# Hybrid attention and recurrence step: copies of turned scores ahead of the exponentials, and five smaller moves of waits and orders

### What is the reference?

```python
h = x @ w_in            # q | compressed, selected, window k,v | gates | HGRN2 q, f, i, g | merge gates
# per block of 128 queries and per branch (dist: query position - key position)
s = q @ k.T * HEAD_DIM ** -0.5 - slopes * dist
p = exp(s - max(s)) / sum(exp(s - max(s)))      # under the branch's mask
o = p @ v
a = gates[0] * o_compressed + gates[1] * o_selected + gates[2] * o_window
r = HGRN2(h)            # gated linear recurrence: decays exp(cumsum(log f)) per head
m = (sigmoid(g_a) * (a @ w_br_a) + sigmoid(g_r) * (r @ w_br_b)) @ w_out
x1 = LN(alpha * x + m)
y = LN(alpha * x1 + relu(x1 @ w_up) ** 2 @ w_down)
```

### What does the change do?

ScalarE's step j copies the turned tiles of job j first and takes the exponentials of the coming jobs after it. VectorE's step takes one coming maximum, then its copy, then further maxima. The turning of the summed output moves from the end of step 4n+3 to behind the scores of step 4n+4. In the sampled tokens' attention two more key pages (8 and 13) have both their copies on ScalarE. The first head's decay in the recurrence moves between the first and second copy of the unit before it. In the merge a wait for one turned output moves from before the first step into the second, with a wait for another step's copy put before the second product. One job of query staging moves from 8 to 9.

```diff
-        Q_HIGH_JOBS, Q_LOW_JOBS = (4, 6, 7, 8), (5, 7, 9, 11)
+        Q_HIGH_JOBS, Q_LOW_JOBS = (4, 6, 7, 9), (5, 7, 9, 11)
...
-        BOTH_ACT = range(4, 8)
+        BOTH_ACT = (4, 5, 6, 7, 8, 13)
...
                 if j < NJ:
                     for x in range(scored(j - 1) + 1, scored(j) + 1):
                         scores(x)
+                if j % 4 == 0 and j >= 8:
+                    turn_sum(j // 4 - 2)
                 if j < NJ:
                     for gi in range(len(groups(j))):
                         turn(j, gi)
...
                 if j % 4 == 2 and j >= 6:
                     turn_parts(j // 4 - 1)
-                if j % 4 == 3 and j >= 7:
-                    turn_sum(j // 4 - 1)
...
             pe.wait_ge(*copied(wstep(HG - 1, 7)))
-            pe.wait_ge(*copied(wstep(HG - 1, 10)))
             for s in range(NM):
                 i, ci = s // 3, s % 3
                 c0, cn = CHUNKS[ci]
+                if s == 1:
+                    pe.wait_ge(*copied(wstep(HG - 1, 10)))
...
                 for ab, a in enumerate((aM, rT)):
                     out = PS[:, product_bank(s, ab), 0:cn]
+                    if s == 0 and ab:
+                        pe.wait_ge(*copied(wstep(HG - 1, 9)))
...
             for j in range(NJ):
-                for x in range(scored(j - 2) + 1 if j else scored(-1), scored(j - 1) + 1):
-                    exp(x)
                 act.wait_ge(t_ps, first_group[j] + 1)
                 if j >= 3:
                     act.wait_ge(pv_ps, (j - 3) // 2 + 1)
                 n = P * len(groups(j)[0])
                 act.activation(PT[j % 3][:, 0, 0:n], PS[:, 4 + first_group[j] % 2, 0:n], ACT.Copy).then_inc(t_act, 1)
+                for x in range(scored(j - 2) + 1 if j else scored(-1), scored(j - 1) + 1):
+                    exp(x)
...
+            def decay(h):
+                act.wait_ge(hf, h + 1)
+                if h >= 1:
+                    act.wait_ge(hk, h)
+                act.activation(lfb, fT[:, h % 2, 0:SEQ], ACT.Ln).then_inc(hl, 1)
+                act.wait_ge(hs, h + 1)
+                act.activation(lfb, lcb, ACT.Exp, scale=-1.0).then_inc(he, 1)
+                act.wait_ge(he, 2 * h + 1)
+                act.activation(lcb, lcb, ACT.Exp).then_inc(he, 1)
+
             for n in range(U_IB, unit_q(0) + 1):
...
-                unit_copy(n)
+                if n == unit_q(0):
+                    unit_copy(n, (0,))
+                    decay(0)
+                unit_copy(n, (1, 2) if n == unit_q(0) else range(3))
                 split_high(act, n + 2, whH[:, n % 2])
...
-            decay(0)
             for h in range(HG):
...
             for j in range(NJ):
-                for x in range(scored(j - 1) + 1, scored(j) + 1):
+                coming = range(scored(j - 1) + 1, scored(j) + 1)
+                for x in coming[:1]:
                     maxima(x)
                 second(j)
+                for x in coming[1:]:
+                    maxima(x)
```

More of the change, by code:

```diff
@@ L2063, in step_copy @@
                                ).then_inc(w_act, 1)
[L2065 to L2073, removed]
             def rms_factors(h):
```

### What does the profiler show before the change?

How to read it: one execution, slowest core, us unless ns; L and a number is a source line. 1 busy time by engine, 2 the same in 40 slices (tenths; PEclk the granted TensorE clock), 3 DMA queues, 4 the chain that set the end, 5 groups by cost and what they waited for, 6 DMA issues and landing times.

```text
span 2021.5 us, 35967 instructions
## 1 busy us (share of the span) xinstructions
PE 1982.9 (98%) x14875; PEld 1756.5 (87%) x14875; DVE 1282.4 (63%) x2190; ACT 741.5 (37%) x1410; POOL 320.2 (16%) x405
## 2 busy tenths in 40 slices
PE   8999999999999999999999999999999999999998
PEld 8897777769679999998999987898888888888896
DVE  3147777656632676676413337768888888888867
ACT  3227777754322545553212021122222222222223
POOL 0030000011400322321000000021222111232206
PEclk9999999999999999999999999999999999999999
DMA  9423010247652222222111222121112111111112
GB/s 232 131 78 112 12 53 2 95 165 248 248 179 56 51 64 61 60 66 80 42 43 52 78 91 78 36 74 42 53 42 72 44 42 42 53 42 60 45 43 84
DMA packets 140750, 159.25 MB, mean 79 GB/s; under 512 B 25842, under 2 KB 122443, under 8 KB 135724
## 3 DMA queue, kind: packets, MB, share of 16 engines
q1 hardware_dynamic: 132556, 114.18, 18.6%
q0 software_dynamic: 8032, 42.78, 6.8%
HBM read 141.36 MB, written 19.76 MB: 80 GB/s over the span
## 4 chain that ended last, share of the span: by engine, by line
PE 90%; DVE 6%; ACT 2%; issue 1%; DMA 0%; POOL 0%; DVEq 0%; SPq 0%; POOLq 0%; ACTq 0%
PE PS L1041 53%; PE PS L1834 12%; PE PS L1311 3%; PE PS L1291 3%; PE PS L1400 3%; PE PS L1729 2%; PE PS L1257 1%; PE PS L1385 1%; PE PS L1259 1%; DVE arena L3057 1%; PE PS L1638 1%; PE PS L1820 1%; PE PS L1320 1%; PE PS L1513 1%; DVE arena L2744 0%
## 5 line engine op out<-in xcount | busy, mean ns | idle before, releaser
L1041 PE MATMUL PS<-x_low,w_high_mlp 128*128 128x344 f32 x1056 | 337.8, 320 | 0.0
L3057 DVE TENSOR_TENSOR arena<-arena,PS 128x512 f32<-128x512 f32 x336 | 224.7, 686 | 95.8 <-PE PS L1834 89.4
L1041 PE MATMUL PS<-x_high,w_low 128*128 128x344 f32 x768 | 246.2, 321 | 0.0
L1041 PE MATMUL PS<-x_high,w_high_mlp 128*128 128x344 f32 x720 | 231.3, 321 | 0.0
L1041 PEld LDWEIGHTS PS<-x_low,w_high_mlp 128*128 128x128 f32 x1056 | 198.2, 188 | 3.0
L1041 PE MATMUL PS<-x_low,w_high_hgrn 128*128 128x344 f32 x600 | 191.9, 320 | 0.0
L2202 ACT ACTIVATE aT<-PS 128x344 f32<-128x344 f32 x90 | 41.0, 455 | 372.2 <-PE PS L1041 313.3
L1834 PE MATMUL PS<-w_down_parts_high,hidden_parts_high 128*128 128x512 f32 x392 | 155.8, 397 | 0.9
L1834 PE MATMUL PS<-w_down_parts_high,hidden_parts_low 128*128 128x512 f32 x392 | 154.1, 393 | 0.0
L1041 PE MATMUL PS<-x_high_a,w_low 128*128 128x344 f32 x480 | 153.5, 320 | 0.0
L1041 PE MATMUL PS<-x_high_b,w_low 128*128 128x344 f32 x468 | 149.6, 320 | 0.0
(11 more groups left out here) (509 smaller groups left out, 4904.6 us busy)
## 6 DMA issues: line engine op xcount, KB each, us to landing
wring<-in_w_in SPq DMA_DIRECT2D x100, 256.0 KB, 3.3
wring<-in_w_up SPq DMA_DIRECT2D x64, 256.0 KB, 3.2
arena<-in_w_down SPq DMA_DIRECT2D x16, 1024.0 KB, 4.9
arena<-in_x_prompt SPq DMA_DIRECT2D x16, 512.0 KB, 3.7
x_high_kept<-x_high_att SPq DMA_DIRECT2D x1, 4128.0 KB, 13.1
arena<-in_w_out SPq DMA_DIRECT2D x2, 2048.0 KB, 7.7
out<-in_cache_win_kv SPq DMA_DIRECT2D x1, 4088.0 KB
out<-arena SPq DMA_DIRECT2D x7, 512.0 KB
```

Of the source, the lines that this page charges most:

```text
L1041: mm = pe.matmul(out, w, x, start=(start and k == 0 and i == 0), stop=(stop and k == tiles - 1 and i == 2))
L3057: ins = dve.tensor_tensor(y, y, sums, ALU.subtract if m == 4 else ALU.add)
```

### How fast was the old version?

| | before |
|---|---|
| time, median of 3 | 2026.33 us (2026.32 to 2027.14) |
| profiled execution, its time and its span | 2023.28 us, 2021.5 us |
| TensorE busy, share of the span | 1982.9 us, 98% |
| VectorE busy | 1282.4 us, 63% |
| ScalarE busy | 741.5 us, 37% |
| stage of the prompt's attention, 156 to 424 us: TensorE, ScalarE, VectorE busy | 258.06, 205.62, 187.99 us of 268.00 |
| granted clock of TensorE | 0.999 of full |

### Did it help?

Slower: a run takes 3.1% more time than it did.

The changed kernel takes 2089.94 us (median of 4 runs, 2084.07 to 2093.22) against 2026.32 us (median of 4 runs of the kernel before): a ratio of 1.0312, 95% interval 1.0296 to 1.0329, so 63.6 us slower. The profiled execution took 2084.07 us with a span of 2082.3 us.

The account below looks back on a forecast made before the run. The prediction took TensorE to bound the kernel. 42 us of new waits and a few us for restarting, against 11 us of gains, made plus 35 us: 2061 us, between 2045 and 2076 us in 8 cases of 10.

Parts of the forecast that it names:

- The mechanism that the prediction named: Attention stage: TensorE's next scores wait for an exponential, now behind ScalarE's copy, which waits for TensorE's own turning.
- its count of 32 steps: Attention from the fifth query tile on: four query tiles, four head pairs and two odd jobs make 32 waits, 42 us.
- the sum of plus 35 us: Whole kernel: 42 us of new TensorE waits and a few us for restarting, against 11 us of gains.
- about 1.3 us in each of 32 steps: TensorE's wait before scores: copy 0.60 us plus exponential 0.8 to 1.1 us, less about 0.25 us of turnings left.
- a few us for restarting TensorE: Added loss of a few us for restarting TensorE, counted beside the 42 us of waits.
- some 11 us: The most TensorE waiting the moves could remove: turned sums, ScalarE's copies, key copies, decayed keys and the merge's wait.
- The wait for the summed output: TensorE's wait on the turned sums, 3.4 us, counted among the waits the moves can take off.
- VectorE's key copies: TensorE's wait on VectorE's copies of keys, 2.5 us, counted among the waits the moves can take off.
- The 1.3 us on the decayed keys: TensorE's wait on the decayed keys, 1.3 us, counted among the waits the moves can take off.
- The waits for ScalarE's copies: TensorE's waits on ScalarE's copies, 3.0 us, counted among the waits the moves can take off.
- The other side: Attention stage: exponentials still end in time and every named wait goes, for 2014 us; faster by over 0.2% given 0.06.

### Why the forecast of "slower" was right and its size too small

**The cause.** The loss is the place of ScalarE's copy. TensorE may write a job's scores only when the exponential of the job that held the banks is done. With the copy first, that exponential waits for the copy, and the copy waits for TensorE's own turning of the step before. So in 32 odd steps TensorE turns, stands still for a copy and an exponential, and goes on. With the copy moved alone, and nothing else of the change, the kernel took 2089.06 us against 2026.66; with all else of the change and the copy put back, 2020.47; with the copy put back in those 32 steps alone, 2024.58. The mechanism that the prediction named is the one that the runs show, and so is its count of 32 steps (15, 17, and so on to 29 of each head pair's 32); three shorter waits of the same kind, 2.6 us in all, stand behind step 31, where a head pair gives way to the next.

**The step that failed: the sum of plus 35 us.** It was made of about 1.3 us in each of 32 steps, 42 us, a few us for restarting TensorE, 11 us of gains against them, and nothing for TensorE's clock. All of these terms erred to the same side.

**The cost of a step: 1.3 us forecast, 1.74 us measured.** The prediction added the copy's 0.60 us and 0.8 to 1.1 us of exponential and took off 0.25 us for turnings that TensorE still has after the first four. There is less to take off: in the kernel before, scores began 0.11 us after the start of the copy (324.12 to 324.23), and 0.05 us after it in the row that the prediction itself read (345.01 to 345.06); in the kernel after they began 1.54 us after it (362.43 to 363.97), with an exponential of 0.89 us. TensorE's listed waits grew by 1.46 us per stretch between two products with the values, at the median, 47.4 us in the 32. With TensorE's clock at full the stretch itself grew by more, 1.74 us at the median and 56.0 us in all. Some 9 us are thus lost around the waits and not in them (with the exponential behind the turnings but ahead of the copy it is the same: 40.7 us of stretch, 32.1 us of listed waits), where the prediction had "a few us for restarting TensorE" without a row for it. In part it is an overlap that a wait takes away: in the kernel before, the scores of the step shown began at 324.23, ahead of the listed end of the turnings (323.48 and 0.82 make 324.30). No run takes the rest apart.

**The gains were counted too high: "some 11 us".** The five other moves alone gained 6.2 us (2020.47 against 2026.66). The wait for the summed output did go, from 3.4 to 0.6 us, and VectorE's key copies all but ceased to hold TensorE (2.5 to 0.8 us), but with them gone the pages themselves were waited for (0.4 us before, 2.4 us with the five moves alone). The 1.3 us on the decayed keys gave way to 1.1 us on a copy of ScalarE's in the recurrence. The waits for ScalarE's copies, which the prediction put at 3.0 us to be gained, stayed at 2.3 to 2.5 us: they are not waits that the copy's place ends.

**A term was missing: the clock.** In the attention stage TensorE's granted clock was 1.00 before. In the profile after, with TensorE busy 15 to 17 of each 20 us, it was 0.83 in one stretch and 0.91 in two, as TensorE stood at 1.2 instead of 2.4 GHz for a part of them. Filling TensorE's waits with 704 small useless products brought the clock back to 0.998 and the time from 2088.45 to 2077.49 us on one chip. The eight runs of the changed kernel say the same: 2078.27 us at 0.998, 2084.07 us at 0.995, 2088.35 to 2090.17 us at 0.992 or 0.993, 2093.22 us at 0.990. Not every fall belongs to the change's waits: between 60 and 90 us, ahead of the stage, the profile after has 0.94, and so has that of the five moves alone. The Trainium skill, "TensorE: Matmul & The Clock Gate", Part 1, says that the gate follows how busy TensorE has been and that its effect varies from run to run of the same kernel; both are seen here.

**The sum as measured.** On one chip the changed kernel lost 61.4 us (2088.45 against 2027.08): 11.0 us that came with the clock, and 50.4 us that stay with the waits filled and the clock up (2077.49). In the profile of the filled kernel the 32 stretches are 56.0 us longer than before and the other 31 are 1.9 us shorter, 54.1 us in all. With the five moves alone these 31 are 4.7 us shorter, so copies ahead cost 2.8 us there too. The 3.7 us between 54.1 and 50.4 were not taken apart; the profiled run of the kernel before (2023.28 us), which the stretches are measured against, lies 3.8 us under its median on that chip.

**The other side** of the prediction, that the exponentials would end in time, did not come: TensorE waited 48.7 us for them in 35 pieces.

### What carries over to other kernels?

Before two operations on one engine change places, follow each one's releaser one step back: work that was released early must not be put behind work that waits for the busiest engine, or that engine ends up waiting for itself. If the released work frees a buffer that this engine needs next, the whole chain (its own last operation, the copy, the exponential) falls on its path, and how many buffers a job takes decides in which steps: here 1.74 us in each of 32 steps. Waits can also cost more than their length, since the clock may fall with them: here 11.0 us beside 50.4. Read each run's granted clock before two medians are compared.

### What did the runs show that was not expected?

- No single wait of TensorE in the attention stage was longer than 1.7 us, and its clock still fell in that stage in both profiled runs of the changed kernel (0.83 in one stretch of 20 us of each). With the waits cut to 1.2 us at most (exponentials behind the turning, ahead of the copy) all four runs had 0.998 or 0.999, and lay within 2.2 us of each other.
- Extra work made the changed kernel faster: 22 small products more in each of 32 waits, 1.39 us of TensorE's time per wait, took 11.0 us off.
